# Expert weight units requested in halves and earlier, and the keys' products of the delta rule joined

**Profile.** How to read it: one execution, slowest core, us unless ns; L and a number is a source line. 1 busy time by engine, 2 the same in 40 slices (tenths; PEclk the granted TensorE clock), 3 DMA queues, 4 the chain that set the end, 5 groups by cost and what they waited for, 6 DMA issues and landing times.

```text
span 1441.2 us, 16830 instructions
## 1 busy us (share of the span) xinstructions
PE 1364.2 (95%) x7132; PEld 760.4 (53%) x7132; DVE 437.6 (30%) x879; ACT 210.9 (15%) x444; POOL 69.5 (5%) x69
## 2 busy tenths in 40 slices
PE   9999999999999999999999989899898998989986
PEld 7886988888888854434434323233243332432322
DVE  3664751263322342212312312132122221222222
ACT  3224213223310210000000000000000000000002
POOL 1122110000044000000000000000000000000000
PEclk9999999999999999999999999999999999999999
DMA  8443342382247689999999999999999999999995
GB/s 256 147 146 116 98 138 88 113 245 89 88 139 264 272 361 428 427 428 427 428 428 427 427 427 428 428 427 427 427 428 428 427 428 427 428 427 428 427 427 237
DMA packets 93325, 470.48 MB, mean 326 GB/s; under 512 B 8347, under 2 KB 64116, under 8 KB 68548
## 3 DMA queue, kind: packets, MB, share of 16 engines
q1 hardware_dynamic: 89940, 467.95, 80.3%
q0 software_dynamic: 656, 1.27, 0.3%
q10 hardware_dynamic: 2656, 0.19, 0.1%
HBM read 468.32 MB, written 1.05 MB: 326 GB/s over the span
## 4 chain that ended last, share of the span: by engine, by line
PE 61%; DMA 33%; DVE 4%; ACT 1%; issue 1%; DVEq 0%; SPq 0%; ACTq 0%
PE psum L495 59%; DMA early<-in_w_gate_up 15%; DMA ring<-in_w_gate_up 11%; DMA spare<-in_w_down 3%; DMA ring<-in_w_down 3%; PE psum L499 2%; DVE early L1430 2%; DMA ring<-in_xattn_w_o 1%; DVE mb L1558 1%; DMA early<-in_gdn_norm_g 0%; ACT early L1111 0%; ACT spare L1111 0%; DVE spare L1430 0%; DVE X L1436 0%; DVE big L1430 0%
## 5 line engine op out<-in xcount | busy, mean ns | idle before, releaser
L495 PE MATMUL psum<-early,big 128*64 128x512 f32 (+1 forms) x2080 | 464.8, 591 | 36.6 <-DMA early<-in_w_gate_up 20.2
L495 PEld LDWEIGHTS psum<-early,big 128*64 128x64 f32 (+1 forms) x2080 | 142.4, 137 | 320.7 <-issue 240.6
L495 PE MATMUL psum<-spare,ring 128*128 128x256 f32 (+1 forms) x1152 | 244.1, 369 | 0.0
L495 PEld LDWEIGHTS psum<-spare,ring 128*128 128x128 f32 x1152 | 206.3, 190 | 29.0 <-issue 4.0
L495 PE MATMUL psum<-ring,big 128*64 128x512 f32 (+1 forms) x864 | 195.0, 548 | 15.7 <-DMA ring<-in_w_gate_up 9.5
L1430 DVE TENSOR_TENSOR X<-X,psum 128x1024 f32<-128x1024 f32 (+1 forms) x74 | 80.9, 1131 | 336.8 <-PE psum L495 336.8
L1111 ACT ACTIVATE big<-psum 128x512 f32<-128x512 f32 x107 | 62.0, 597 | 776.9 <-PE psum L499 444.5
L495 PEld LDWEIGHTS psum<-ring,big 128*64 128x64 f32 (+1 forms) x864 | 81.4, 148 | 110.9 <-issue 76.2
L495 PE MATMUL psum<-big 128*128 128x128 f32 (+2 forms) x772 | 129.3, 396 | 0.7 <-ACT big L1111 0.7
L495 PEld LDWEIGHTS psum<-big 128*128 128x128 f32 (+2 forms) x772 | 84.0, 192 | 54.8 <-issue 53.0
L1433 DVE TENSOR_SCALAR big<-psum 128x512 f32<-128x512 f32 x64 | 41.2, 686 | 219.9 <-PE psum L495 219.9
(11 more groups left out here) (176 smaller groups left out, 742.9 us busy)
## 6 DMA issues: line engine op xcount, KB each, us to landing
early<-in_w_gate_up SPq DMA_DIRECT2D x84, 2048.0 KB, 38.8
early<-in_w_down SPq DMA_DIRECT2D x41, 2048.0 KB, 40.0
ring<-in_w_gate_up SPq DMA_DIRECT2D x32, 2048.0 KB, 38.9
ring<-in_w_in SPq DMA_DIRECT2D x34, 1024.0 KB, 5.2
spare<-in_w_down SPq DMA_DIRECT2D x11, 2048.0 KB, 39.7
spare<-in_w_gate_up SPq DMA_DIRECT2D x10, 2048.0 KB, 38.7
ring<-in_w_down SPq DMA_DIRECT2D x10, 2048.0 KB, 40.3
ring<-in_xattn_w_kv SPq DMA_DIRECT2D x4, 1024.0 KB, 5.4
```

What stands on the lines that cost most here:

```text
L495: return pe.matmul(out, lhsT, rhs, start=start, stop=stop)
```

**Timings so far.**

| what | value |
|---|---|
| time, median of 3 runs | 1444.11 us |
| time of the profiled execution | 1443.0 us, span 1441.2 us |
| TensorE busy | 1364.2 us (95%) |
| VectorE busy | 437.6 us |
| bytes moved by DMA | 470.48 MB, mean 326 GB/s |
| DMA rate from 600 to 700 us | 428 GB/s, share 1.01 |
| TensorE waits for DMA from 525 us to the end | 20.2 + 16.1 + 9.5 + 4.9 + 4.5 us |
| TensorE waits for DMA between 512 and 700 us | none listed |
| TensorE waits for the cross attention's output weights, once | 0.7 us |
| DMA share from 500 to 505 us | 0.00 |
| requests for units 6 and 7 (`ring<-in_w_gate_up`) | 508.05 us |
| request for unit 8 (`spare<-in_w_down`) | 512.98 us |
| first request that takes a used unit's place | 521.91 us |

**Computes.**

```python
h = rms_norm(x, attn_norm_g[l])
(g_q, g_k, g_v, ...) = jnp.split(h @ w_in[l], cuts, axis=-1)
# gated delta rule, for each head and each chunk
a_mat = jnp.where(strict, jnp.einsum('bhnid,bhnjd->bhnij', kb, k) * decay, 0.0)
t_mat = lax.linalg.triangular_solve(a_mat + eye, eye, lower=True, unit_diagonal=True)
qk = jnp.einsum('bhnid,bhnjd->bhnij', q, k) * decay
...
# memory cross attention
s = jnp.einsum('bthd,bmhd->bhtm', q, k).astype(jnp.float32) * (XATTN_DH ** -0.5)
o = jnp.einsum('bhtm,bmhd->bthd', softmax(s), v).reshape(bsz, seq, XATTN_HEADS * XATTN_DH)
return (o.astype(h.dtype) @ w_o)
...
# mixture of experts
logits = (hf @ router_w + router_b).astype(jnp.float32)
top_v, top_e = lax.top_k(logits, TOP_K)
gu = xb @ w_gu[e] + b_gu[e]
y = clamped_swiglu(gu) @ w_dn[e] + b_dn[e]
```

**Patch.** Units 6 and 8 are requested in two halves, unit 7 and the first half of unit 8 as soon as the queries of the cross attention are done, the first half of unit 6 when half of the output projection is done. To make room, the four 512 KB chunks of the output weights share two ring slots, and the normalized activations for the router go to the second half of `spare` (`x3T`). The output weights' requests no longer have units 2 to 5 between them. In the delta rule, the product of keys with keys and that with queries are one matmul with 256 columns in place of two with 128, and eight more filler matmuls stand ahead of the wait for `tc_ok`; VectorE reads the two products from other places in PSUM.

```diff
-    pre_goal = [table_goal[-1] + 4, table_goal[-1] + 8, table_goal[-1] + 110]
+    pre_goal = [table_goal[-1] + 4, table_goal[-1] + 8, table_goal[-1] + 118]
...
         hT = spare[:, 0:KT * SEQ].rearrange("p (a b) -> p a b", b=SEQ)
+        x3T = spare[:, KT * SEQ:].rearrange("p (a b) -> p a b", b=SEQ)
...
+        def xo_rows(c):
+            return ring[:, c // 2, c % 2 * XH * SLOT:(c % 2 + 1) * XH * SLOT].rearrange("p (k n) -> p k n", k=XH)
...
-                if n == DN_BEFORE:
-                    for i in range(2, 4):
-                        unit(i)
-                    sp.wait_ge(s["prep_ok"], 1)
-                    for i in range(4, 6):
-                        unit(i)
-                    sp.dma_start(mbf.rearrange("p (k n) -> p k n", k=2), stream[UNITS][:, 0:2, :]).then_inc(s["tenth_in"], 16)
-                if n >= RING:
+                if n >= N_XO:
+                    sp.wait_ge(s["proj_done"], N_XQ - 1 + (n - N_XO) // 2)
+                elif n >= RING:
                     sp.wait_ge(s["proj_done"], n - RING + 1)
...
+            for i in range(2, 4):
+                unit(i)
+            sp.wait_ge(s["prep_ok"], 1)
+            for i in range(4, 6):
+                unit(i)
+            sp.dma_start(mbf.rearrange("p (k n) -> p k n", k=2), stream[UNITS][:, 0:2, :]).then_inc(s["tenth_in"], 16)
+
+            def half_unit(n, h):
+                k = stream[n].shape[1] // 2
+                sp.dma_start(units[n][:, 2 * D * h:2 * D * (h + 1)].rearrange("p (k n) -> p k n", k=k), stream[n][:, k * h:k * (h + 1), :]).then_inc(unit_in[n], 16)
+
+            sp.wait_ge(s["proj_done"], N_XQ + 2)
+            unit(7)
+            half_unit(8, 0)
+            sp.wait_ge(s["proj_done"], N_XO + 2)
+            half_unit(6, 0)
             sp.wait_ge(s["proj_done"], N_END)
-            for n in range(6, 8):
-                unit(n)
+            half_unit(6, 1)
             sp.dma_start(rowsY, stream[UNITS][:, 3, :]).then_inc(s["tenth_in"], 16)
             sp.wait_ge(s["lg_mm"], 2)
-            unit(8)
+            half_unit(8, 1)
...
-                        mm(PB[4 + b % 2][:, tile(m)], cT[:, k, tile(t)], cT[:, k, tile(t)])
-                        last = mm(PB[6 + b % 2][:, tile(m)], cT[:, k, tile(t)], cT[:, q, tile(t)])
+                        last = mm(PB[4 + 2 * (b % 2) + h][:, t * SEQ:(t + 1) * SEQ].rearrange("p (a b) -> p a b", b=P), cT[:, k, tile(t)], cT[:, q:k + 1:HEADS, tile(t)])
...
-                        w = ring[:, slot, 0:kt * SLOT].rearrange("p (k n) -> p k n", k=kt)
-                        if t == 0:
+                        w = xo_rows(c) if n0 == N_XO else rw(slot)
+                        if t == 0 and n0 == N_XO:
+                            pe.wait_ge(s["rope_xo_in"], 16 + 16 * 4)
+                        elif t == 0:
                             pe.wait_ge(ring_in[slot], 16 * ((n0 + c) // RING + 1))
...
-                tt(flat2(AT[:, m, :]), EDB[:, e, :, :].rearrange("p a b c -> p (a b c)"), PB[4 + b % 2], ALU.mult)
-                tt(flat2(QKm[:, m, :]), EDm[:, e, :, :].rearrange("p a b c -> p (a b c)"), PB[6 + b % 2], ALU.mult).then_inc(s["kk_ok"], 1)
+                both = psum[:, 4 * 512:].rearrange("p (w h t i n) -> p w h t i n", h=2, w=2, t=TT, i=2)[:, b % 2]
+                tt(AT[:, m, :].rearrange("p (h t) n -> p h t n", t=TT), EDB[:, e, :, :], both[:, :, :, 1, :], ALU.mult)
+                tt(QKm[:, m, :].rearrange("p (h t) n -> p h t n", t=TT), EDm[:, e, :, :], both[:, :, :, 0, :], ALU.mult).then_inc(s["kk_ok"], 1)
...
-            norm_out(3, 1, hT)
+            norm_out(3, 1, x3T)
```

More of the change, by code:

```diff
@@ L127, in build @@
     N_END = len(chunks)
-    GU_BEFORE, DN_BEFORE = N_XQ, N_XO + 2
+    GU_BEFORE = N_XQ
     def gu_unit(e, q):
@@ L298, in build @@
         xqT, xoT = big[:, 24:28, :], big[:, 28:32, :]
-        names = """id_in eps_ok zeros_ok gsplit x1_in rows1_in c_in rope_in rows_in x_in mem_in wba_in ab_in w2_in rt_in gbrow_in bias_in fg_in out_out
+        names = """id_in eps_ok zeros_ok gsplit x1_in rows1_in c_in rope_xo_in rows_in x_in mem_in wba_in ab_in w2_in rt_in gbrow_in bias_in fg_in out_out
         cols_tr rinv_n xn_n tr_n hT_n
@@ L430, in _ @@
                         unit(i)
-                if n == DN_BEFORE:
-                    for i in range(2, 4):
-                        unit(i)
-                    sp.wait_ge(s["prep_ok"], 1)
-                    for i in range(4, 6):
-                        unit(i)
-                    sp.dma_start(mbf.rearrange("p (k n) -> p k n", k=2), stream[UNITS][:, 0:2, :]).then_inc(s["tenth_in"], 16)
-                if n >= RING:
+                if n >= N_XO:
+                    sp.wait_ge(s["proj_done"], N_XQ - 1 + (n - N_XO) // 2)
+                elif n >= RING:
                     sp.wait_ge(s["proj_done"], n - RING + 1)
                 k = src.shape[1]
-                dst = ring[:, n % RING, 0:k * src.shape[2]].rearrange("p (k n) -> p k n", k=k)
-                sp.dma_start(dst, src).then_inc(ring_in[n % RING], 16)
+                dst = xo_rows(n - N_XO) if n >= N_XO else ring[:, n % RING, 0:k * src.shape[2]].rearrange("p (k n) -> p k n", k=k)
+                sp.dma_start(dst, src).then_inc(s["rope_xo_in"] if n >= N_XO else ring_in[n % RING], 16)
                 if n == RING:
-                    sp.dma_start(R[:, :], a["rope"]).then_inc(s["rope_in"], 16)
+                    sp.dma_start(R[:, :], a["rope"]).then_inc(s["rope_xo_in"], 16)
                 if n == W1_AT[3]:
@@ L934, in _ @@
                         pe.wait_ge(s["hT_n"], 13 + 2 * t + k // 4)
-                    last = mm(PB[t][:, 0:NE], hT[:, k, t * P:(t + 1) * P], w_rt[:, k, :], k == 0, k == KT - 1)
+                    last = mm(PB[t][:, 0:NE], x3T[:, k, t * P:(t + 1) * P], w_rt[:, k, :], k == 0, k == KT - 1)
                 last.then_inc(s["lg_mm"], 1)
@@ L993, in landed @@
             def landed(n):
-                return 16 if n < UNITS else 16 * ((n - UNITS - 1) // UNITS + 2) + (16 if slot(n) < 2 else 0)
+                return (16 if n < UNITS else 16 * ((n - UNITS - 1) // UNITS + 2) + (16 if slot(n) < 2 else 0)) + (16 if slot(n) in (6, 8) else 0)
             def from_unit(w):
@@ L1050, in down @@
                     else:
-                        dn_unit_mm(from_unit(units[slot(n)]), j, lambda k: pe.wait_ge(ring_in[k], 16 * (len(chunks[k::RING]) + 1))).then_inc(s["unit_used"], 1)
+                        dn_unit_mm(from_unit(units[slot(n)]), j, lambda k: pe.wait_ge(ring_in[k], 16 * (len(chunks[k:N_XO:RING]) + 1))).then_inc(s["unit_used"], 1)
             def scatter_mm(e, landed, each):
@@ L1604, in _ @@
             dve.wait_ge(s["qcopy"], 1)
-            dve.wait_ge(s["rope_in"], 16)
+            dve.wait_ge(s["rope_xo_in"], 16)
             cos, sin = R[:, R_COS:R_COS + SEQ], R[:, R_SIN:R_SIN + SEQ]
@@ L1721, in _ @@
             residual(N_XO, 1, 0)
-            norm_out(3, 0, hT)
+            norm_out(3, 0, x3T)
             scale_rows(3, 0, X, x3n)
```

**Outcome.** Run time stayed within half a per cent, down by 0.36%.

| | kernel before | kernel after |
|---|---|---|
| time, median of 13 runs each | 1447.67 us (1441.98 to 1450.09) | 1441.27 us (1440.29 to 1443.4) |
| ratio of the two | | 0.9964, 95% interval 0.9952 to 0.9976 |
| profiled execution | 1443.0 us, span 1441.2 us | 1442.11 us, span 1440.2 us |
| mean granted clock in that profile | 0.999 | 0.995 |

The change makes the kernel faster by 0.36% (0.24 to 0.48%), 5.2 us of 1447.67. The ratio isn't that of the two medians, which lie 6.4 us apart (the means 5.5 us), because the times of before are spread unevenly; from here on a saving in us behind a ratio is that ratio's share of the time before. The two profiles differ by 0.9 us only: that of before is one of its quickest executions, and that of after lost time to a lower clock at 10 to 20 us and at 330 to 340 us.

A forecast was written before the change was run, and what follows sets the result against it. The prediction took the expert weight stream to bound the kernel from about 510 us, and TensorE ahead of that. TensorE's 4.8 us and the queue's 3 us made 7.8 us saved, giving 1436.3 us, range 1431.0 to 1441.5 us.

The forecast's parts named there:

- What bounds the kernel: Whole kernel: the expert weight stream at 428 GB/s bounds it from about 510 us; ahead of that TensorE sets the pace.
- How much is put into the hole: DMA's idle time around 495 to 510 us: early requests put 4 MB, or 9.8 us of streaming, there.
- How much of it survives: Expert weight requests, thinnest at 568 us: only the queue's depth of about 3 us comes back from the early units.
- The joined products: Delta rule: sixteen matmuls of 379 ns replace 32 of 273 to 275 ns, saving 2.7 us.
- The wait for the inversion: Delta rule: eight projections (3.0 us) fill TensorE's 2.2 us wait; 0.8 us taken off for cover missing at the end.
- The output weights: Cross attention: TensorE's wait of 0.7 us for the output weights goes.
- The sum: Whole kernel: 4.8 us from TensorE and 3 us of the queue make 7.8 us, giving 1436.3 us.
- The way to a slower time: Output chunks and early units delay TensorE's cross attention needs, strided VectorE reads lengthen the inversion's start: 1447 us; slower, chance 0.03.

The follow-up runs named there:

- the requests without TensorE's part: The changed kernel with the joined products and the moved filler matmuls taken back, against the kernel before: 1442.38 us, ratio 0.9972.
- the trace of 1449.88 us: One of four more profiles of the kernel before, with nothing changed: 1449.88 us.

**Why the prediction was right and where it was wrong.**

The main cause of the measured 0.36% (ratio 0.9964, interval 0.9952 to 0.9976) is that TensorE no longer waits for the inversion in the delta rule (2.15 us) and for the cross attention's output weights (0.7 us), so it reaches the experts earlier. With the eight filler matmuls moved ahead of the first wait and nothing else changed, the kernel took 0.9977 of the time before (0.9966 to 0.9988), 3.3 us. With the earlier output weights and the join as well, but with the expert units 6 to 8 requested as late as before, it took 0.9965 (0.9951 to 0.9978), as good as the full change. The early expert units, which the change gives most of its lines to, come last, with 1.1 us in the traces. The times can't divide the gain more finely: the requests without TensorE's part took 0.9972 (0.9959 to 0.9985), 4.1 us, which with 3.3 us is more than the whole.

**What bounds the kernel: right.** I said that the stream of expert weights bounds it from 510 us and TensorE ahead of that. In every trace the stream moved with TensorE's arrival at the experts: in two kernels with early units a delay of 5.4 us there left the stream 4.3 us late, and an arrival 1.7 us earlier brought it 2.8 us ahead, the difference of 1.1 us being the early units each time.

**How much is put into the hole: right.** I said 9.8 us of streaming; the stream's lead was 9.3 us at 510 us.

**How much of it survives: a cap was right, its place and its size were not.** I said that the places are full before TensorE releases the first one, and that only the depth of the queue survives, about 3 us, read from a landing time of 10.4 us at 568 us. 1.1 us survive, in the trace of the change and in two others, whether 2 MB or 4 MB came early; the times alone can't show that much, as the change with these units requested late took 0.9965 of the time before, and the full change 0.9964. The lead was lost before the place that I had looked at: 2.3 us between 510 and 520 us, 4.1 us while DMA idled to 525 us, 2.1 us by 545 us, most of it from 525 to 540 us, where the rate was 359 to 374 GB/s for 413 to 434 before, and 0.6 us by 575 us. The step took one landing time for the whole refill and kept the rate at 428 GB/s for a queue that had just run empty. From 522.75 to 533.56 us TensorE let out requests for 4.19 MB only, 388 GB/s, so a queue without backlog could not move 428 GB/s there, early units or not; a request of 1 MB landed after 5.8 us in place of 9.5 us. Why the rate stayed at 372 GB/s from 535 to 540 us, with two requests of 2 MB under way, stays open.

**The joined products: this step failed.** I said that 16 matmuls of 379 ns in place of 32 of 273 ns save 2.7 us. They save 0.23 us, in the pair of traces of the whole change and in that of joined against separate products. The durations in the rows run from a start to an end, and the next start comes before that end. What counts is the distance of starts, 0.112 and 0.216 us for a record of 128 and of 256 columns: the cost goes by columns, and their number stays. The step also charged one record for each matmul, where a float32 matmul stands in the trace as two: 64 records of 0.112 us are 7.2 us, 32 of 0.216 us are 6.9 us.

**The wait for the inversion: right, and more than its own length.** I said that eight projections of 3.0 us fill the 2.2 us. They do (by the distance of starts they take 3.5 us), and the matmuls behind them wait for ScalarE 0.3 us longer, where I had taken off 0.8 us. What I left out is the clock: in four of six traces with the wait the granted clock falls behind it (0.66 to 0.74 in a window of five us), at a cost of 1.7 us, and in none of five traces with the fillers ahead. Over the six traces that is 1.1 us on average, so in that stretch the part, with the join, is worth 2.1 to 3.8 us and 3.2 us in the mean, beside 3.6 us by time. Not all of that is shown to last to the end: near 335 us the lower clock cost 1.7 us on average in the six traces and 2.4 us in the five, and the mean granted clock of whole executions was 0.9952 both before (29) and with the fillers and the join alone (12). That mean also counts low clock in the stream of experts, where the trace of 1449.88 us has some at 960 us and falls no further behind. The time before was also not one number: 1444 or 1448.5 us, by where the clock falls, and the profile that the sum rested on was the only one of five with no low clock ahead of the end.

**The output weights: right, a little more than said.** I said 0.7 us. The stretch from the output projection to the router took 19.41 us before and 18.42 us after, 1.0 us; the other six traces with the late output weights took 18.88 to 19.44 us there, which makes 0.5 to 1.0 us.

**The sum.** 3 us of queue and 4.8 us of TensorE made 7.8 us and 1436.3 us. By the traces it is 1.1 us of early units, 2.1 us of wait and cover with the join, 1.1 us of clock behind the wait on average, and 0.5 to 1.0 us of output weights: 4.8 to 5.3 us, or 4.1 to 4.6 us if the 0.7 us more of low clock near 335 us belong to it, beside 5.2 us measured (3.5 to 7.0). Two misses, 1.9 us for the queue and 2.5 us for the join, were partly made up for by terms that came out larger and by one that I had left out (the clock), which is luck. The measured 1441.27 us lies 5.0 us above the forecast and just inside its range. It is 2.8 us below the 1444.11 us that the forecast started from, the median of three executions; thirteen gave 1447.67 us. The way to a slower time did not come about: nothing that TensorE needs in the cross attention came later.

**What stays open.** Near 335 us, behind a group of matmuls that write 15 columns, the clock falls too, and costs 0, 1.7 or 3.4 us. It did so in three of six traces with the wait at 202 us (3.4 us each) and in all five with the fillers ahead (1.7 us in three, 3.4 us in two). Whether moved fillers make it more frequent there, and so give back a part of what they gain, or whether that is chance, these eleven traces can't tell. The first 102 us vary by 2.6 us from trace to trace, in the same code in all kernels.

**What to carry to other kernels.**

Price a matmul by the distance to the next one's start, not by its duration: joining two products into one with as many columns as both saves almost nothing. Bytes that come early into a bounded number of places are worth only what the queue can keep once the first place is released; look at how fast places come free right behind that moment (388 GB/s here, less than the stream's 428) before doing much to request earlier (2 MB did as much as 4 MB here). A wait of 2 us on TensorE can cost nearly twice its length through the clock behind it, so look for filler work for it early on, and take several profiles of a kernel whose times lie in two groups.

**What the runs showed of the hardware.**

- Behind a wait of 2.1 to 2.2 us on TensorE the granted clock fell to the lower of its levels for a part of the next 5 us (mean 0.66 to 0.74) in four of six traces of the same instructions, and not in the other two. The Trainium skill, page "TensorE: Matmul & The Clock Gate", section "What's actually happening", says that the clock gate looks at activity in a free-running way that does not start anew with the kernel; by that rule one and the same wait is hit in some executions and not in others, and the traces agree.
- Near 335 us the clock fell with TensorE counted as busy 5.00 of 5.00 us, behind matmuls with 15 columns each.
- DMA counted as fully busy (share 0.97 to 1.00) moved 359 to 374 GB/s just after its queue had run empty, with requests coming in at 388 GB/s, and 428 GB/s with requests waiting. A share of 1.00 alone did not show the full rate.
- A float32 matmul stood in the trace as two records, 0.112 us from start to start with 128 columns and 0.216 us with 256, while a record's duration read 0.273 and 0.379 us.
